# Output products grouped at the head of each attention-and-recurrence step, and four row loads moved to its middle

## The chip, the cores and the metric

One Trainium2 chip, one of its cores. The metric is device time in microseconds (us) from the first to the last instruction of a launch, the median of 3 runs.

## The reference, cut to what matters

Two transformer-like layers run one after the other on a sequence of 2048 tokens of width 1024. The first layer projects the tokens, runs five mixers beside each other (spatial gating, forgetting attention, mLSTM, RWKV-7, memory attention), multiplies each by a gate, and adds a projection of the concatenation to x:

```
mixed = concat([y * silu(z) for y, z in (gating, fox, mlstm, rwkv, memory)])   # 5 x 256 = 1280 columns
x = x + mixed @ w_out                                                          # w_out is 1280 x 1024
```

The second layer projects again and runs a sparse attention and a gated linear recurrence. Only the last third of the first layer matters here: forgetting attention ("fox"), RWKV and gating, and the product with `w_out`.

## The kernel before, in words

The kernel is written by hand, with its own semaphores. It works in stages, one after another. The stage of this change is `fox_rwkv_and_gating` (L1062). Its loop runs 18 steps, k = 0 to 17, one for each tile of 128 tokens and two at the end. Every step is a block with a barrier at its end: all engines stop there and start the next step together.

In step k several pieces of work are laid over each other, each written as generators for the engines:

- `rwkv_front` of tile k: the token shift on DVE (L2465, L2468, L2471), the low-rank gates (PE L2563 to L2568, DVE L2485, ACT L2436, DVE L2489), the cumulative sums (PE L2571 to L2576), exponentials (ACT L2445 to L2447), scaled rows on DVE (L2501 to L2506), their transposes (PE L2582), small products (L2595), and seven levels of a triangular inverse (L2556).
- `rwkv_back` of tile k-1, which carries the recurrent state (PE L2684, L2686, L2691).
- `fox_attend` of tile k: logits of four heads in pieces of 512 keys (PE L1671, DVE L1642), exponentials (ACT L1611), transposes (PE L1695) and the weighted sum (PE L1705). The number of pieces is 1 in steps 0 to 3, 2 in steps 4 to 7, 3 in 8 to 11 and 4 in 12 to 15.
- `fox_prepare` and `sgu_tile` of tile k+1.
- `out_product` of tile k-2 (steps 2 to 15): 60 matmuls of 128x128 by 128x512 (L1417, L1418, L1420), two halves n of the columns, ten row blocks j, and three matmuls for each j. The weight `w_out` was split in a high and a low part and lies in HBM. It comes in slices of 256 KB, two for each j, through five slots of `fox_ow`. The first slice of a j feeds two matmuls (L1417, L1418), the second feeds one (L1420). From step 3 on the first five slices are loaded at the end of the step before (`ahead`).
- `out_turn` of tile k-1, which transposes the finished mixer rows for the next product (L1336).

The order on each engine is set by `together` (L162). A generator yields a place between 0 and 1 before each portion, and the portions of all pieces are issued in the order of their places; equal places go by the order of the pieces. An engine then takes its list strictly in order: an instruction that waits for a semaphore holds all that is behind it. The same holds for the DMA issues on SP, where a refill of a weight slot waits until PE has used the slot. The places that matter for PE at the head of a step, before the change, are:

```
out_product   0.005 + 0.4 n + 0.037 j       (three matmuls)
logits h, p   (0.3 + 2 h + 1.6 p / pieces) / 12
rwkv_back     1/40 (L2684, L2686), 8/40 (L2691)
rwkv_front    6/76 (L2563), 8/76 (L2567), 14/76 (L2571), 20/76 (L2582)
```

So in a step with two pieces PE does the products of j = 0, the first logits piece (0.025), `rwkv_back` (0.025), j = 1, L2563, j = 2, the second logits piece, L2567, j = 3, j = 4, L2571, j = 5, the logits of head 1, L2691, transposes, j = 6, logits, L2582. DVE's list is: L2465, L2468, L2471, the first L1642, the key norms (L2476 to L2482), gating (L641 to L644), `fox_prepare` (L1787 to L1793), the second L1642, L2485, L2489. With four pieces the first L1642 has a place below 3/76 and stands ahead of L2471.

SP issues, from the head of a step on: the store of the last finished rows of x, the load of gate rows z (place 0.02), the first refill of a weight slot, three loads of `mixed` rows (`out_loads`, 0.04), further refills, the load of x rows (512 KB, at slice 10), and at 0.15 the two loads of RWKV rows (L2384 and L2388, 540 KB each).

Of the kernel before, what the change touches and what calls it, by code (L numbers as in the profile page):

```python
# [21 lines left out]
P = 128  # L22
# [1039 lines left out]
def fox_rwkv_and_gating(nc, c, w, proj, mixed, split_d, x_out, raw):  # L1062
# [4 lines left out]
    with ExitStack() as ctx:  # L1067
# [76 lines left out]
        for k in range(TILES + 2):  # L1144
# [20 lines left out]
            with step(nc, names) as (block, s):  # L1165
# [10 lines left out]
                if k < 2:  # L1176
                    branches.append(out_split(ob, s, k))
                elif k < TILES:
                    branches.append(out_product(c, ob, s, k - 2, k > 2))
# [32 lines left out]
OUT_K = MIX1 // P  # L1212
OUT_SLOTS = 5
# [76 lines left out]
def out_part(b, t, j):  # L1290


    if j in OUT_FOX:
        return b.fb.y[:, t % 2].rearrange("p h d -> p (h d)")[:, (j - OUT_FOX[0]) * P:(j - OUT_FOX[0] + 1) * P]
    if j >= 8:
        return b.rb.y[:, t % 2].rearrange("p h d -> p (h d)")[:, (j - 8) * P:(j - 7) * P]
    return b.m[:, j * P:(j + 1) * P]
# [5 lines left out]
def out_loads(b, m, sp, arrived, t):  # L1303
    tok = slice(t * P, (t + 1) * P)
    sp.dma_start(m[:, 0:GW], b.mixed[tok, 0:GW]).then_inc(arrived, 16)
    sp.dma_start(m[:, 2 * GW:3 * GW], b.mixed[tok, 2 * GW:3 * GW]).then_inc(arrived, 16)
    sp.dma_start(m[:, 3 * GW:4 * GW], b.mixed[tok, 4 * GW:5 * GW]).then_inc(arrived, 16)


def out_turn(c, b, s, t, split):  # L1310


    mS, m, bank = b.mS, b.m, b.bank
    at = lambda g: 0.84 + 0.045 * g

    def sync(sp):
        yield 0.75 if split else 0.04
        if split:

            sp.wait_ge(s.os_lo, 4)  # L1320
        out_loads(b, m, sp, s.om_in, t)

    def tensor(pe):
        for g, (j0, n) in enumerate(OUT_GROUPS):
            yield at(g)
            if g == 0:
                pe.wait_ge(s.om_in, 48)
                pe.wait_ge(s.ry_done, 1)
                if t:

                    pe.wait_ge(s.o_added, 2)
            else:

                pe.wait_ge(s.o_lo, g)
            for j in range(n):
                p = pe.transpose(bank[:, j * P:(j + 1) * P], out_part(b, t, j0 + j), c.ident)  # L1336
            p.then_inc(s.o_turned, 1)

    def scalar(act):
        for g, (j0, n) in enumerate(OUT_GROUPS):  # L1340
            yield at(g) + 0.012
            if split and g == 0:

                act.wait_ge(s.os_out0, 64)
                act.wait_ge(s.os_out1, 64)
            act.wait_ge(s.o_turned, g + 1)
            act.activation(mS.hi[:, j0:j0 + n], bank[:, 0:n * P].rearrange("p (k t) -> p k t", t=P), ACT.Copy)\
               .then_inc(s.o_hi, 1)

    def vector(dve):  # L1350
        for g, (j0, n) in enumerate(OUT_GROUPS):
            yield at(g) + 0.022
            dve.wait_ge(s.o_hi, g + 1)
            dve.tensor_tensor(mS.lo[:, j0:j0 + n], bank[:, 0:n * P].rearrange("p (k t) -> p k t", t=P),
                              mS.hi[:, j0:j0 + n].bitcast(F32), ALU.subtract).then_inc(s.o_lo, 1)

    return {"sync": sync, "tensor": tensor, "scalar": scalar, "vector": vector}


def out_product(c, b, s, t, ahead):  # L1360


    tok = slice(t * P, (t + 1) * P)
    mS, x, wr, bank = b.mS, b.x, b.wr, b.bank
    arrived = (s.ow_in0, s.ow_in1, s.ow_in2, s.ow_in3, s.ow_in4)
    slices = [(n, j, a) for n in range(2) for j in range(OUT_K) for a in range(2)]
    halves = x[:].rearrange("p (n c) -> p n c", n=2)
    at = lambda n, j: 0.005 + 0.4 * n + 0.37 * j / OUT_K
    cols = lambda n: slice(n * 512, (n + 1) * 512)

    def sync(sp):
        yield 0.0
        if not ahead:
            for q in range(OUT_SLOTS):
                weights(sp, q, arrived[q])
        if t:
            sp.dma_start(b.x_out[(t - 1) * P:t * P, :], x[:]).then_inc(s.ox_stored, 16)
        for q in range(OUT_SLOTS, len(slices)):
            n, j, a = slices[q - OUT_SLOTS]
            yield at(n, j + 0.5 * a + 0.5)  # L1380
            if q == 2 * OUT_SLOTS:
                if t:
                    sp.wait_ge(s.ox_stored, 16)
                sp.dma_start(x[:], b.x_old[tok, :]).then_inc(s.ox_in, 16)

            sp.wait_ge(s.o_used, q - OUT_SLOTS + 1)
            weights(sp, q, arrived[q % OUT_SLOTS])
        yield at(1, OUT_K) + 0.02
        if t + 3 < TILES:
            sp.wait_ge(s.o_used, len(slices))  # L1390
            for q in range(OUT_SLOTS):
                weights(sp, q, s.ow_ahead)
            yield 1.0
            sp.wait_ge(s.ow_ahead, 16 * OUT_SLOTS)

    def weights(sp, q, signal):
        n, j, a = slices[q]
        sp.dma_start(wr[:, q % OUT_SLOTS].bitcast(F32), b.split_d[OUT_ROWS[j], a, :, cols(n)]).then_inc(signal, 16)

    def landed(pe, q):  # L1400
        if not ahead:
            pe.wait_ge(arrived[q % OUT_SLOTS], 16 * (q // OUT_SLOTS + 1))
        elif q >= OUT_SLOTS:

            pe.wait_ge(arrived[q % OUT_SLOTS], 16 * (q // OUT_SLOTS))

    def tensor(pe):
        for n in range(2):
            for j in range(OUT_K):
                q = (n * OUT_K + j) * 2  # L1410
                yield at(n, j)
                if j == 0 and n == 1:

                    pe.wait_ge(s.o_added, 1)
                landed(pe, q)
                whi, wlo = wr[:, q % OUT_SLOTS], wr[:, (q + 1) % OUT_SLOTS]
                pe.matmul(bank, mS.hi[:, j], whi, start=(j == 0), stop=False)  # L1417
                pe.matmul(bank, mS.lo[:, j], whi, start=False, stop=False).then_inc(s.o_used, 1)  # L1418
                landed(pe, q + 1)
                pe.matmul(bank, mS.hi[:, j], wlo, start=False, stop=(j == OUT_K - 1)).then_inc(s.o_used, 1)  # L1420

    def vector(dve):
        for n in range(2):
            yield at(n, OUT_K) + 0.01
            dve.wait_ge(s.o_used, 2 * OUT_K * (n + 1))
            if n == 0:
                dve.wait_ge(s.ox_in, 16)
            dve.tensor_tensor(halves[:, n], halves[:, n], bank, ALU.add).then_inc(s.o_added, 1)

    return {"sync": sync, "tensor": tensor, "vector": vector}  # L1430


# [137 lines left out]
def fox_attend(c, b, s, proj, k, turns):  # L1570
# [23 lines left out]

    def sync(sp):
        if k + 1 < TILES:
            yield 0.02
            sp.dma_start(b.z[:, (k + 1) % 2], proj[(k + 1) * P + PAD:(k + 2) * P + PAD, B_Z:B_Z + GW])\
              .then_inc(s.z_ahead, 16)
            yield 0.9  # L1600
            sp.wait_ge(s.z_ahead, 16)
# [96 lines left out]
    def weigh(pe, h, p):  # L1698
# [9 lines left out]
        m.then_inc(s.f_weighed, 1)  # L1708

    return {"sync": sync, "scalar": scalar, "vector": vector, "tensor": tensor}  # L1710


# [669 lines left out]
def rwkv_loads(b, sp, arrived, proj, i, free=None):  # L2382

    sp.dma_start(b.x[:, i % 3], proj[i * P + PAD:(i + 1) * P + PAD, D_0:D_0 + D_W]).then_inc(arrived, 16)  # L2384
    if free is not None:

        sp.wait_ge(free, 1)
    sp.dma_start(b.pv[:], proj[i * P + PAD - 1:(i + 1) * P + PAD - 1, D_0:D_0 + D_W]).then_inc(arrived, 16)  # L2388
    return 32
# [6 lines left out]
def rwkv_front(c, B, s, proj, i):  # L2396
# [7 lines left out]
    x = B.x[:, i % 3]  # L2404
# [10 lines left out]

    def sync(sp):
        if i + 1 < TILES:
            yield 0.15
            n = rwkv_loads(B, sp, s.r_ahead, proj, i + 1, s.shifted)
            yield 0.9  # L2420
            sp.wait_ge(s.r_ahead, n)
# [138 lines left out]
    def tensor(pe):  # L2560
# [38 lines left out]
        for l in range(LEVELS):  # L2599
# [7 lines left out]
            if l:  # L2607
# [5 lines left out]
                blocks(pe, l, b2, lambda h: Pm[:, h], lambda h: XT[:, h], [(HIGH, LOW, HIGH)]).then_inc(s.xt_ps, 1)  # L2613

    return {"sync": sync, "scalar": scalar, "vector": vector, "tensor": tensor}


# [1328 lines left out]
```

## Time and profile before

| | us |
|---|---|
| median of 3 runs | 5008.44 (5006.63 to 5010.34) |
| profiled execution, its own time | 5015.02 |
| its span from first to last instruction | 5013.4 |
| TensorE busy in the span | 4250.0 (85%) |
| mean granted clock of TensorE | 0.857 of full speed |
| start of step 3 to the end of step 15 | 1449.4 to about 2490 |

The times of the trace are counted from the start of the span. A step is taken to begin with its L2465, the first work of DVE after the barrier. The granted clock has two levels: 1.00 is 2.4 GHz and 0.50 is 1.2 GHz; a mean between them says how the stretch was divided.

### The profile page before, as it was taken

To read this page: it belongs to the slowest core of one execution; us is meant where nothing else is said; L and a number is where in the kernel's file an instruction comes from. 1 tells how busy PE (TensorE), PEld (TensorE's weight loads), DVE (VectorE), ACT (ScalarE), POOL (GpSimd) and SP (SyncE) were. 2 spreads that over 40 slices of the span, in tenths; PEclk is the share of its full clock that TensorE was granted. 3 is DMA by queue.
4 is the path that set the end of the run, shared out by engine and by line. 5 is a ranking of instruction groups with operands and counts; after the bars stand their busy time and mean duration, and the time that the engine had idled before them with its cause. 6 is when DMAs were issued, how large, how long until landed. Compare 5 with 4: busy or idle time off the path is not lost. (4 is left out here: it accounts for less than half of the span.)

```text
span 5013.4 us, 66174 instructions
## 1 busy us (share of the span) xinstructions
PE 4250.0 (85%) x23522; PEld 3149.5 (63%) x23522; DVE 2656.4 (53%) x5590; ACT 1937.1 (39%) x4022; POOL 732.9 (15%) x755
## 2 busy tenths in 40 slices
PE   7997899985788899989879999977788887877589
PEld 5885777775566666666658888833344444555467
DVE  3113444444566655555411111068889888888546
ACT  3112232323333333333311101034677767767621
POOL 3111111100100000000000000022223333434500
PEclk9998999986588888989889999966578887787789
DMA  5326656664465555454352211210000001010033
GB/s 187 123 108 218 221 201 226 199 214 148 143 215 198 194 172 177 158 173 154 113 183 90 82 66 69 59 60 19 19 20 20 20 20 38 20 39 18 32 136 116
DMA packets 293737, 585.32 MB, mean 117 GB/s; under 512 B 47944, under 2 KB 80364, under 8 KB 293244
## 3 DMA queue, kind: packets, MB, share of 16 engines
q1 hardware_dynamic: 293408, 581.10, 34.1%
q8 instruction: 187, 3.06, 0.3%
q14 instruction: 142, 1.16, 0.1%
HBM read 453.03 MB, written 127.94 MB: 116 GB/s over the span
## 5 line engine op out<-in xcount | busy, mean ns | idle before, releaser
L3051 PE MATMUL ds_big<-ds_ikT,ds_iqT 64*128 64x512 f32 (+3 forms) x608 | 385.2, 767 | 76.3 <-ACT ds_iqT L3028 56.4
L3518 POOL TENSOR_TENSOR ds_E<-ds_bT 128x256 f32<-128x256 f32 x112 | 72.1, 643 | 2410.9 <-ACT ds_bT L3487 2232.1
L301 PE MATMUL g_acc<-g_ws_hi,g_hT_hi 128*128 128x512 f32 (+1 forms) x1024 | 386.9, 378 | 0.0
L302 PE MATMUL g_acc<-g_ws_lo,g_hT_hi 128*128 128x512 f32 (+1 forms) x1024 | 385.3, 376 | 0.0
L303 PE MATMUL g_acc<-g_ws_hi,g_hT_lo 128*128 128x512 f32 (+1 forms) x1024 | 385.2, 376 | 0.0
L529 PE MATMUL mm_big<-mm_gw_hi,mm_ghT_hi 128*128 128x512 f32 (+1 forms) x768 | 322.0, 419 | 30.9 <-PEq L134 30.9
L3107 DVE TENSOR_SCALAR_CACHE_REDUCE ds_seen<-ds_eq,ds_num 128x2048 uint16<-128x2048 uint16 (+13 forms) x224 | 331.3, 1479 | 26.3 <-issue 4.3
L531 PE MATMUL mm_big<-mm_gw_hi,mm_ghT_lo 128*128 128x512 f32 (+1 forms) x768 | 303.2, 395 | 0.0
L530 PE MATMUL mm_big<-mm_gw_lo,mm_ghT_hi 128*128 128x512 f32 (+1 forms) x768 | 302.7, 394 | 0.0
L3147 ACT ACTIVATE ds_signs<-ds_lo,ds_at 128x2048 bf16<-128x2048 uint16 (+13 forms) x224 | 291.3, 1301 | 2.1 <-issue 0.7
L328 DVE COPY g_stage<-g_acc 128x512 f32<-128x512 f32 (+1 forms) x64 | 41.5, 649 | 459.2 <-PE g_acc L303 459.2
L3014 DVE SCALAR_TENSOR_TENSOR ds_score<-ds_rel,ds_iw,ds_score 128x512 f32<-128x512 f32 (+3 forms) x266 | 216.4, 817 | 67.5 <-ACT ds_rel L3035 50.5
L3051 PEld LDWEIGHTS ds_big<-ds_ikT,ds_iqT 64*128 64x128 f32 x608 | 108.4, 235 | 213.8 <-issue 81.2
L347 ACT ACTIVATE g_stage<-g_acc 128x512 f32<-128x512 f32 (+1 forms) x64 | 36.2, 566 | 502.4 <-PE g_acc L303 502.4
L3035 ACT ACTIVATE ds_rel<-ds_big 128x512 f32<-128x512 f32 (+3 forms) x304 | 162.8, 539 | 171.1 <-PE ds_big L3051 94.4
L3626 PEld LDWEIGHTS ds_big<-ds_E 128*128 128x128 f32 x896 | 135.9, 231 | 133.8 <-POOL ds_E L3525 65.9
L303 PEld LDWEIGHTS g_acc<-g_ws_hi,g_hT_lo 128*128 128x128 f32 x1024 | 193.7, 189 | 35.4
L301 PEld LDWEIGHTS g_acc<-g_ws_hi,g_hT_hi 128*128 128x128 f32 x1024 | 193.9, 189 | 35.0
L302 PEld LDWEIGHTS g_acc<-g_ws_lo,g_hT_hi 128*128 128x128 f32 x1024 | 193.9, 189 | 34.8
L3399 PE MATMUL ds_big<-ds_pT,ds_ct 128*128 128x128 f32 x1088 | 168.4, 299 | 50.5 <-ACT ds_pT L3309 50.1
L1627 ACT ACTIVATE fox_pT<-fox_big 128x512 f32<-128x512 f32 (+3 forms) x160 | 85.4, 534 | 325.1 <-PE fox_big L1695 324.9
L1031 PE MATMUL fp_acc<-fp_ws_hi,fp_hT_hi 128*128 128x512 f32 (+1 forms) x528 | 198.1, 375 | 10.4 <-issue 5.3
(550 smaller groups left out, 10117.7 us busy)
## 6 DMA issues: line engine op xcount, KB each, us to landing
fox_ow<-halves SPq DMA_DIRECT2D x600, 256.0 KB, 3.2
mm_ghT_hi<-turned SPq DMA_DIRECT2D x96, 512.0 KB, 4.0
mm_ghT_lo<-turned SPq DMA_DIRECT2D x96, 512.0 KB, 5.1
proj<-g_stage SPq DMA_DIRECT2D x112, 256.0 KB, 2.0
proj<-mm_gstage SPq DMA_DIRECT2D x80, 256.0 KB, 5.0
mm_x<-proj SPq DMA_DIRECT2D x64, 256.0 KB, 3.7
second_raw<-in_w_in SPq DMA_DIRECT2D x56, 256.0 KB, 4.0
proj<-fp_stage SPq DMA_DIRECT2D x48, 256.0 KB, 2.0
```

Source lines behind the costliest of these rows:

```text
L301: pe.matmul(sums, hT.hi[:, k, tile], wt.hi[:, k, 0:width], start=(k == 0), stop=False)
L302: pe.matmul(sums, hT.hi[:, k, tile], wt.lo[:, k, 0:width], start=False, stop=False)
L303: mm = pe.matmul(sums, hT.lo[:, k, tile], wt.hi[:, k, 0:width], start=False, stop=(k == KD - 1))
L529: pe.matmul(sums, b.hT.hi[:, u % 3, k], wt.hi[:, k, 0:width], start=(k == 0), stop=False)
L530: pe.matmul(sums, b.hT.hi[:, u % 3, k], wt.lo[:, k, 0:width], start=False, stop=False)
L531: m = pe.matmul(sums, b.hT.lo[:, u % 3, k], wt.hi[:, k, 0:width], start=False, stop=(k == KD - 1))
L1031: pe.matmul(sums, hT.hi[:, j % 3, n], ws.hi[:, n, at], start=(n == 0), stop=False)
L3014: d = dve.scalar_tensor_tensor(out=score[:, x:x + wd], in0=rel[:, n % 2, 0:wd], scalar=sg, in1=score[:, x:x + wd], op0=ALU.mult, op1=ALU.add)
L3051: pe.matmul(big[:, n % 2, 0:wd], iqT[o, h // 2], b.ikT[o, x:x + wd], start=True, stop=True)\
L3107: dve.tensor_scalar(seen, hi, cand, 0.0, ALU.is_ge, ALU.add, accum_out=count)
L3147: act.activation(signs, lo, ACT.Sign, bias=now, accum_out=sums[:, bit:bit + 1])
L3399: m = pe.matmul(big[:, 5, h * P:(h + 1) * P], b.ct[:, x // P + t], pT[:, (h * NP + p) % 2, t], start=(p == 0 and t == 0), stop=(x + (t + 1 ...
```

## The change

In steps 3 to 15 the first eight matmuls of `out_product` (all of j = 0 and j = 1, and two of j = 2) get places below 0.001, ahead of everything else on PE. They use the five slices that are loaded already. The ninth follows at 0.025, behind the first logits piece and `rwkv_back`; the other seven j of the first half are spread from 0.08 to 0.38. In all steps the third matmul of a j gets a place of its own, a little behind the first two. A refill of a slot is issued 0.004 behind the use of the slot. The store of x rows goes behind the first five refills, the load of x rows to slice 15. The loads for the next step move: `mixed` rows from 0.04 to 0.44, gate rows z from 0.02 to 0.5, the two RWKV loads from 0.15 to 0.55. No arithmetic is added or removed.

```
@@ out_turn, sync
-        yield 0.75 if split else 0.04
+        yield 0.75 if split else 0.44
@@ out_product
-    at = lambda n, j: 0.005 + 0.4 * n + 0.37 * j / OUT_K
+    def at(n, j, a=0):
+        if n == 0 and j < 3 and ahead:
+            return 0.0002 * j if (j, a) != (2, 1) else 0.025
+        if n == 0 and ahead:
+            return 0.08 + 0.3 * (j - 3 + 0.4 * a) / (OUT_K - 3)
+        return 0.005 + 0.4 * n + 0.37 * (j + 0.4 * a) / OUT_K
@@ out_product, sync
-        if t:
-            sp.dma_start(b.x_out[(t - 1) * P:t * P, :], x[:]).then_inc(s.ox_stored, 16)
         for q in range(OUT_SLOTS, len(slices)):
             n, j, a = slices[q - OUT_SLOTS]
-            yield at(n, j + 0.5 * a + 0.5)
-            if q == 2 * OUT_SLOTS:
+            yield at(n, j, a) + 0.004
+            if q == OUT_K and t:
+                sp.dma_start(b.x_out[(t - 1) * P:t * P, :], x[:]).then_inc(s.ox_stored, 16)
+            if q == OUT_K + 5:
                 if t:
                     sp.wait_ge(s.ox_stored, 16)
                 sp.dma_start(x[:], b.x_old[tok, :]).then_inc(s.ox_in, 16)
@@ out_product, tensor
                 pe.matmul(bank, mS.lo[:, j], whi, start=False, stop=False).then_inc(s.o_used, 1)
+                yield at(n, j, 1)
                 landed(pe, q + 1)
@@ fox_attend, sync
-            yield 0.02
+            yield 0.5
@@ rwkv_front, sync
-            yield 0.15
+            yield 0.55
```

## Rows read from the trace of the kernel before

**Rows 1.** The page, part 2: the span in 40 slices.
```profile
PEclk9998999986588888989889999966578887787789
```
**Rows 2.** Stretches, 20 us each: length, busy PE, PEld, DVE, ACT, POOL, PEclk, DMA, GB/s.
```profile
1515.40:1535.40 20.00, 18.67 (x54) 13.59 (x55) 12.19 (x29) 10.50 (x24) 0.00 (x0) 0.59 0.79 274
1590.20:1610.20 20.00, 18.57 (x68) 12.72 (x68) 15.28 (x38) 11.36 (x26) 0.00 (x0) 0.76 0.83 281
...
1892.10:1912.10 20.00, 20.00 (x55) 14.07 (x56) 13.05 (x31) 9.69 (x19) 0.00 (x0) 0.54 0.68 230
...
2142.10:2162.10 20.00, 18.82 (x58) 12.83 (x59) 13.45 (x33) 9.88 (x18) 0.00 (x0) 0.67 0.73 246
2230.90:2250.90 20.00, 19.05 (x68) 13.31 (x69) 14.28 (x36) 9.97 (x18) 0.00 (x0) 0.73 0.74 247
2316.50:2336.50 20.00, 18.36 (x73) 13.07 (x73) 15.19 (x38) 10.55 (x19) 0.00 (x0) 0.83 0.83 285
```
**Rows 3.** Stretches of step 12 between changes of the clock, columns as in rows 2.
```profile
2142.10:2152.70 10.60, 10.57 (x28) 7.39 (x29) 7.81 (x16) 4.69 (x8) 0.00 (x0) 0.50 0.59 198
2152.80:2159.50 6.70, 5.55 (x27) 3.68 (x26) 5.03 (x17) 2.72 (x6) 0.00 (x0) 1.00 0.85 287
2159.60:2169.70 10.10, 10.10 (x34) 6.96 (x34) 4.25 (x13) 5.24 (x14) 0.00 (x0) 0.50 0.56 200
```
**Rows 4.** Timeline of PE in step 5 (start, us, engine, line, tiles, idle before).
```profile
1591.16 0.63 PE L1420 MATMUL fox_big<-fox_ow,fox_mS_hi 128*128 128x512 f32 x1
1591.59 1.91 PE L1671 MATMUL fox_big<-second_raw,fox_q 65*128 65x512 f32 x2
1593.29 0.63 PE L2684 MATMUL fox_big<-fox_S,fox_XT 128*128 128x128 f32 x2
...
1595.71 0.77 PE L1417 MATMUL fox_big<-fox_ow,fox_mS_hi 128*128 128x512 f32 x1
...
1602.96 0.70 PE L2571 MATMUL fox_big<-fox_wa,consts_sb 128*128 128x256 f32 x2
```
**Rows 5.** Stretches from L2571 to L2582 in steps 5 and 14, columns as in rows 2.
```profile
1602.96:1611.46 8.50, 6.73 (x35) 4.83 (x35) 4.54 (x14) 5.50 (x17) 0.00 (x0) 1.00 0.95 347
2331.17:2339.50 8.33, 8.33 (x48) 6.09 (x49) 5.24 (x16) 6.95 (x18) 0.00 (x0) 1.00 0.79 288
```
**Rows 6.** Timeline of DVE in step 5.
```profile
1594.62 0.69 DVE L1642 CUSTOM_DVE_ANT_0 fox_L<-fox_big,consts_sb 128x512 f32<-128x512 f32 x1
...
1600.99 0.69 DVE L2485 TENSOR_TENSOR fox_wa<-fox_big,fox_par 128x512 f32<-128x512 f32 x1 [0.31 <-PE fox_big L2568]
```
**Rows 7.** Timeline of step 14, DVE and then PE.
```profile
2319.91 0.69 DVE L1642 CUSTOM_DVE_ANT_0 fox_L<-fox_big,consts_sb 128x512 f32<-128x512 f32 x1 [0.38 <-PE fox_big L1671]
...
2320.53 1.25 DVE L2471 TENSOR_TENSOR fox_x<-fox_x,fox_pv 128x1056 f32<-128x1056 f32 x1
...
2329.21 0.68 DVE L2485 TENSOR_TENSOR fox_wa<-fox_big,fox_par 128x512 f32<-128x512 f32 x1
...
2331.17 0.70 PE L2571 MATMUL fox_big<-fox_wa,consts_sb 128*128 128x256 f32 x2 [1.60 <-DVEq L2491]
```
**Rows 8.** Timeline of PE: the first L2582 of steps 4, 5, 9, 12, 13, 14.
```profile
1539.60 1.06 PE L2582 MATMUL fox_big<-consts_sb,fox_tl 128*128 128x128 f32 x4
...
1611.46 0.60 PE L2582 MATMUL fox_big<-consts_sb,fox_tl 128*128 128x128 f32 x4
...
1916.89 0.66 PE L2582 MATMUL fox_big<-consts_sb,fox_tl 128*128 128x128 f32 x4
...
2170.88 0.60 PE L2582 MATMUL fox_big<-consts_sb,fox_tl 128*128 128x128 f32 x4
...
2254.79 0.60 PE L2582 MATMUL fox_big<-consts_sb,fox_tl 128*128 128x128 f32 x4
...
2339.50 0.60 PE L2582 MATMUL fox_big<-consts_sb,fox_tl 128*128 128x128 f32 x4
```
**Rows 9.** Tile fox_ow over steps 2 to 15: idle time (us, times) of PE and its weight loads.
```profile
  DMA fox_ow<-halves: 46.8, 53
```

## Prediction

> **What bounds the kernel now.** I first read the line of the granted clock on the page [rows 1]. The stage of the change lies in slices 11 to 20, where the digits fall to 5 and 6 between stretches of 8 and 9: the clock drops at the end of every step, when PE runs out of work before the barrier, and comes back some way into the next. Then I cut out the first 20 us of single steps [rows 2]. PE is busy for 18.4 to 20 of them, so PE is what the head of a step runs on, but the mean clock is 0.54 in step 9, 0.59 in step 4, 0.76 in step 5 and 0.83 in step 14. As there are two levels, a mean m says that 40(1-m) us went at the lower one: 18.4, 16.4, 9.6 and 6.8 us. I take steps 8, 10 and 11 to be like step 9, steps 3, 6 and 7 like 5, and 15 like 13.
>
> The third view is step 12, cut where its clock changes [rows 3]. It goes 10.6 us low, then 6.7 us at full, and falls again for 10.1 us. In the 6.7 us PE was busy for only 5.55, in the 10.1 us behind them all the time. So a clock that is up falls again inside a head when PE starves there. What such a fall costs: L2582, the first PE work that needs the whole gate chain, starts 28.8 us into step 12 and 23.9 us into step 13, which had no second fall [rows 8], counted from the start of its stretch [rows 2]. That is 4.9 us for 10.1 us of low clock, the half that doubled durations give. Behind L2582 I take PE as filled, so what is gained or lost there I carry to the end of the step.
>
> The fourth view is what PE waits for in that chain. In step 14, the one with the earliest rise, PE stood idle for 1.60 us before L2571, until DVE released it [rows 7].
>
> **The change, part by part.** Nothing is computed more or less. Of 60 matmuls in a step, eight come first instead of three, and two more than before lie ahead of L2582.
>
> *The eight products.* At the low clock one starts every 0.43 us (1591.16 to 1591.59) [rows 4], so eight take 3.4 us with no wait between, for their five slices are loaded a step ahead. That is the densest start a head can have. No row shows how soon the clock follows such a start. Bounds: at once (below 3 us), or not before the 9.6 us of step 5. I take 4.2 us, as PE goes on with the first logits without a stop.
>
> *PE then runs ahead.* For step 5: the two matmuls of the first logits piece took 1.7 us low (1591.59 to 1593.29), `rwkv_back` 2.4 (to 1595.71) [rows 4]. From 4.2 us on they take half: logits done at 4.7, `rwkv_back` at 5.9, the ninth product at 6.1, L2563 and the rest of the list up to L2568 at about 8.7, the products of j = 4 and 5 (six, 1.3 us) at 10.0. There PE has nothing left before L2571.
>
> *DVE does not get faster.* Its first L1642 waits for the first logits piece, which now comes behind five more products: 4.9 us into step 5 instead of 4.4. From there to L2485 its list runs almost without a gap (a single wait of 0.31) [rows 6], so L2485 starts at about 11.0 instead of 10.8, and L2571 at 13.0 instead of 12.8 [rows 4]. So PE stands for 3 us at full clock, nearly twice the 1.60 us of step 14. In step 14 the first L1642 stands ahead of L2471 [rows 7], and a start at 4.9 instead of 3.4 us holds up the shift by 1.5 us. L2571 then comes between 14.7 (DVE makes up for all of it in later waits for logits) and 16.2; I take 15.2. For step 9, with three logits pieces, I take 13.5, between step 5's two and step 14's four.
>
> *So the clock falls a second time.* I expect this in most steps at 14 to 15 us, after the stand before L2571. From L2571 to L2582 PE has 6.7 us of work in step 5 and 8.3 us in step 14, both at full clock [rows 5]. For step 9 I take 8.3 less one logits piece at full (0.9), 7.4. Each is 0.2 us less after the change, one product moved out. How long the second low stretch lasts: 10.1 us is the nearest row [rows 3], a bound above; below, 6 us. I take 8, because the list behind L2571 (logits, `rwkv_back`, transposes) has little to wait for.
> - Step 5: 1.2 us at full from 13.0 to 14.2, then 8 us low do 4.0, and the last 1.3 at full: L2582 at 23.5, against 21.3 [rows 8]. Less 0.4 us for two products already done: 1.8 us lost.
> - Step 9: 0.7 at full, 4.0 low, 2.5 at full: 24.7, less 0.4, against 24.8: 0.5 us gained.
> - Step 14: low from 15.2 on, 4.0, then 4.1 at full: 27.3, less 0.4, against 23.0: 3.9 us lost. Steps 13 and 15: 3.0 lost. Step 12 (28.8 before): 1.9 gained. Step 4 (24.2 before, also fallen twice): 1.1 gained.
>
> Sum: lost 4 x 1.8 + 3.9 + 2 x 3.0 = 17.1; gained 4 x 0.5 + 1.9 + 1.1 = 5.0; net 12.1 us. Heads with one and the same start saw their clock rise after anything from 6.8 to 18.4 us, so the early rise will not come in all of them: I count 10 of 13 steps and leave the others as they are, 9.3 us lost.
>
> *The loads.* On SP, the store of x, z and three `mixed` loads no longer stand ahead of the first refills, and the RWKV rows no longer run into the refills of the first half. PE and its weight loads waited 46.8 us for slices in steps 2 to 15 [rows 9], both counted, so the gain is at most half, 23 us. But much of it lies in heads where PE would stand for DVE anyway. In the middle the same 1.1 MB meet the refills of the second half, at full clock, and can cost as much. Their users (place 0.84 and the next step) are far off, nothing waits for the loads themselves. I take a gain of 2 us, with both ends at 10.
>
> The sum is 9.3 - 2 = 7.3 us on the profiled execution of 5015.0 us, itself 6.6 us above the median. Carried to the median: 5008.4 + 7.3, about **5016 us**.
>
> **Rivals.**
> - *A, the clock holds.* If PE's stand does not bring it down, L2582 comes at 13.0 + 6.5 = 19.5 in step 5, 13.5 + 7.2 = 20.7 in step 9, 15.2 + 8.1 = 23.3 in step 14. With the 0.4 us, gains of 2.2 (four steps), 4.5 (four), 0.1, 1.0 (two), 5.9 and 5.1: 39.9 us, in 10 of 13 steps 31, with the loads 33: 4975. For it: steps 13 and 14 had stands and kept their clock. Against: their stands were half as long, and step 12 fell. The Trainium skill ("TensorE: Matmul & The Clock Gate", section "Why this matters for your kernels") says to keep the engine busy without a break to reach the full clock; by that alone the dense start would pay as in A. The same page, section "HAM oscillation", describes a kernel that starts slowly again after each wait, and by it the forecast holds. The trace agrees with the second in step 12.
> - *B, slower: the second low stretch is long.* If it lasts as in step 12 or longer, say 11 us, each of 13 steps loses another 1.5 us, 15 in 10 steps: 5031. It decides from about 9 us on. For it: step 12 itself, where PE was full and the clock still low.
> - *C, the dense start raises nothing early.* Then the heads are as before, with three products more ahead of L2563 (1.3 us low) that fill later stands: 5008, within 3 us of before.
>
> **How the numbers follow.** Forecast 0.40, A 0.25, B 0.20, C 0.15. The bound below is A less part of its heads, 4982, the bound above B with a few us for the loads, 5036. Two runs of this kernel can differ by 0.2%, 10 us, without a change; that is what "same" means. Faster: A and a little of the forecast and C, 0.30. Same: most of the forecast and C, 0.37. Slower: B and the part of the forecast above 5018, 0.33. The forecast and C together, the likeliest sign, span 4999 to 5024.
>
> **What would show it.** In the heads of the changed kernel: eight matmuls of `fox_ow` at 0.43 us; the clock up by about 4 us in ten steps; L2571 idle for 3 us with DVE as releaser; stretches of 0.50 again from 14 us on; the first L2582 later than before in steps 13 to 15. If PEclk over 20 us is above 0.85 in most steps, A is right. If L2571 starts well before 13 us, my reading of DVE's list is wrong. If PE waits for `fox_ow` in the middle of a step, the loads were costed too low.

## The result, and the profile after

The changed kernel takes 4977.58 us (median of 4 runs, 4973.13 to 4981.78) beside 5009.39 us for the kernel before on the same chip: a ratio of 0.994 [0.9922, 0.9957] (in brackets the 95% interval). It is faster by some 30 us; the forecast of 5016 us and its range, which began at 4982, did not hold it. The profiled execution takes 4980.74 us, its span is 4979.1 us.

Line numbers behind `out_product` are 7 or 8 higher in the changed kernel: L1417, L1418, L1420 are L1424, L1425, L1428; L1671 is L1679, L2563 is L2571, L2571 is L2579, L2582 is L2590, L2491 is L2499.

The line of the granted clock of the page, which answers to [rows 1]:
```profile
PEclk9998999996589898989899999966578887788789
```
Four digits differ from [rows 1]: an 8 became a 9 in slices 9, 13, 15 and 21. The 6 and the 5 in slices 10 and 11 are the same in both kernels and lie ahead of step 2; a slice of 125 us is longer than a step, so this line can't show what happens inside a head, the first 20 us of a step. The stretches of 20 us at the head of steps 4, 5, 9, 12, 13 and 14, columns as in [rows 2]:
```profile
1510.80:1530.80 20.00, 17.94 (x91) 13.25 (x91) 15.51 (x40) 12.28 (x30) 0.00 (x0) 0.92 0.75 240
1578.20:1598.20 20.00, 18.53 (x79) 13.53 (x80) 15.43 (x39) 11.54 (x27) 0.00 (x0) 0.81 0.66 224
1875.80:1895.80 20.00, 18.61 (x87) 13.08 (x87) 16.62 (x42) 12.17 (x27) 0.00 (x0) 0.91 0.72 237
2113.80:2133.80 20.00, 16.85 (x58) 11.90 (x59) 13.35 (x33) 9.86 (x18) 0.00 (x0) 0.76 0.66 210
2202.90:2222.90 20.00, 17.09 (x58) 12.02 (x59) 13.45 (x33) 9.93 (x18) 0.00 (x0) 0.76 0.64 210
2291.90:2311.90 20.00, 17.29 (x58) 12.01 (x59) 13.60 (x33) 9.98 (x18) 0.00 (x0) 0.76 0.63 211
```
Step 9 went from 0.54 to 0.91 and does 87 matmuls in its first 20 us instead of 55. Step 14 went the other way, from 0.83 to 0.76. With 40(1-m) us low in a stretch of mean m, as in the prediction, the heads of steps 3 to 15 have 111 us at the lower level instead of 165.

Steps 10, 11 and 12, cut where the clock changes, as in [rows 3] (10 and 12 in three parts, 11 in two; "low" is the lower of the two levels):
```profile
1953.40:1957.90 4.50, 4.48 (x10) 3.21 (x11) 4.16 (x5) 3.30 (x5) 0.00 (x0) 0.50 0.45 136
1957.90:1968.10 10.20, 8.88 (x43) 5.93 (x41) 7.99 (x23) 3.93 (x10) 0.00 (x0) 1.00 0.82 275
1968.10:1975.00 6.90, 6.90 (x23) 5.27 (x23) 3.31 (x11) 3.96 (x12) 0.00 (x0) 0.51 0.37 128
2035.40:2039.80 4.40, 4.37 (x9) 3.14 (x10) 4.17 (x5) 3.19 (x4) 0.00 (x0) 0.50 0.42 134
2039.80:2055.40 15.60, 14.50 (x73) 9.88 (x73) 12.11 (x36) 8.76 (x24) 0.00 (x0) 1.00 0.79 258
...
2113.80:2118.30 4.50, 4.50 (x10) 3.21 (x11) 2.91 (x4) 3.15 (x3) 0.00 (x0) 0.50 0.47 145
2118.30:2128.60 10.30, 7.62 (x36) 4.83 (x34) 8.66 (x23) 2.15 (x7) 0.00 (x0) 1.00 0.88 266
2128.60:2138.80 10.20, 9.73 (x31) 7.63 (x31) 4.25 (x14) 5.84 (x13) 0.00 (x0) 0.50 0.21 78
```
In step 12 the low start is 4.5 us instead of 10.6, but the second low stretch is still there, as long as before. Step 10 falls a second time too; step 11, whose head is the same work, keeps its clock. PE's timeline, the head of step 5, a product of j = 5 in step 6, and the L2579 of steps 9, 12 and 14, as in [rows 4, 7]:
```profile
1578.17 0.77 PE L1424 MATMUL fox_big<-fox_ow,fox_mS_hi 128*128 128x512 f32 x1 [2.35 <-PEq L134]
1578.73 0.63 PE L1425 MATMUL fox_big<-fox_ow,fox_mS_lo 128*128 128x512 f32 x1
...
1581.29 0.63 PE L1425 MATMUL fox_big<-fox_ow,fox_mS_lo 128*128 128x512 f32 x1
1581.72 1.38 PE L1679 MATMUL fox_big<-second_raw,fox_q 65*128 65x512 f32 x2
...
1587.58 0.40 PE L1428 MATMUL fox_big<-fox_ow,fox_mS_hi 128*128 128x512 f32 x1
1589.45 0.79 PE L1424 MATMUL fox_big<-fox_ow,fox_mS_hi 128*128 128x512 f32 x1 [1.47 <-DMA fox_ow<-halves]
...
1591.07 1.22 PE L2579 MATMUL fox_big<-fox_wa,consts_sb 128*128 128x256 f32 x2
...
1658.31 0.79 PE L1424 MATMUL fox_big<-fox_ow,fox_mS_hi 128*128 128x512 f32 x1 [1.83 <-DMA fox_ow<-halves]
...
1888.66 0.70 PE L2579 MATMUL fox_big<-fox_wa,consts_sb 128*128 128x256 f32 x2 [0.50 <-DVEq L2499]
...
2129.07 1.22 PE L2579 MATMUL fox_big<-fox_wa,consts_sb 128*128 128x256 f32 x2 [3.15 <-DVEq L2499]
...
2306.86 1.22 PE L2579 MATMUL fox_big<-fox_wa,consts_sb 128*128 128x256 f32 x2 [2.71 <-DVEq L2499]
```
The eight products are there at 0.43 us each, and PE does run ahead and then stands, that is, sits idle until what it waits for is there. In steps 5 and 6 it stands for a slice, before the first product of j = 5 (1.47 and 1.83 us); in step 9 for 0.50 us, in steps 12 and 14 for about 3 us for DVE. The first L2590 of steps 4, 5, 9, 12, 13, 14, as in [rows 8]:
```profile
1528.93 0.66 PE L2590 MATMUL fox_big<-consts_sb,fox_tl 128*128 128x128 f32 x4
...
1597.49 0.60 PE L2590 MATMUL fox_big<-consts_sb,fox_tl 128*128 128x128 f32 x4
...
1895.84 0.66 PE L2590 MATMUL fox_big<-consts_sb,fox_tl 128*128 128x128 f32 x4
...
2141.87 0.60 PE L2590 MATMUL fox_big<-consts_sb,fox_tl 128*128 128x128 f32 x4
2230.70 0.60 PE L2590 MATMUL fox_big<-consts_sb,fox_tl 128*128 128x128 f32 x4
2319.52 0.60 PE L2590 MATMUL fox_big<-consts_sb,fox_tl 128*128 128x128 f32 x4
```
In the step it comes at 18.1, 19.3, 20.0, 28.1, 27.8 and 27.6 us, instead of 24.2, 21.3, 24.8, 28.8, 23.9 and 23.0. So the gain sits mostly in the steps whose clock holds. Steps 13 and 14 lose 3.9 and 4.6 us, and steps 3, 6 and 7, which fall for 13.6 us or more, lose 1.6 to 3.5. Steps 3 to 15 together, up to the first work of DVE in step 16, took 1039.6 us before and take 1021.8: 17.7 of the 34.3 us between the two profiled executions. The other 16.6 us lie in stages that the change does not touch (and in steps 0 to 2), whose time differs from run to run: the part behind step 15 took 2509 to 2532 us in the profiles of this study.

### The profile page after: what moved, and what is told of

It is laid out like the page before. It is cut to its first block and busy times, and to the rows that moved or that the text cites. A ratio compares the mean times of both kernels' runs of the same rounds, so it can differ in the third digit from the quotient of the medians.

```text
span 4979.1 us, 66174 instructions
## 1 busy us (share of the span) xinstructions
PE 4215.4 (85%) x23522; PEld 3122.5 (63%) x23522; DVE 2660.2 (53%) x5590; ACT 1936.3 (39%) x4022; POOL 735.7 (15%) x755
```

## The experiments

Two theories stood at first. C: the gain is the early rise of the clock in the heads. L: it is the loads, by way of the slices. The first runs take the change apart and repeat both kernels. "Low in the heads" below is the time at the lower clock in the first 20 us of steps 3 to 15, and "slice waits" PE's waits for slices in those steps. Both come from one profiled execution of each kernel, which can lie at either end of the spread of its runs; the ratios come from all its runs.

**The heads alone** (transfers at their old places):
```
@@ out_turn, sync
-        yield 0.75 if split else 0.44
+        yield 0.75 if split else 0.04
@@ out_product, sync
+        if t:
+            sp.dma_start(b.x_out[(t - 1) * P:t * P, :], x[:]).then_inc(s.ox_stored, 16)
         for q in range(OUT_SLOTS, len(slices)):
...
-            if q == OUT_K and t:
-                sp.dma_start(b.x_out[(t - 1) * P:t * P, :], x[:]).then_inc(s.ox_stored, 16)
-            if q == OUT_K + 5:
+            if q == 2 * OUT_SLOTS:
@@ fox_attend, sync
-            yield 0.5
+            yield 0.02
@@ rwkv_front, sync
-            yield 0.55
+            yield 0.15
```


> The eight products and the places of the first half as changed, all loads where they were before. Theory C (the clock's early rise in the heads is the gain): within 5 us of the changed kernel, 4972 to 4983; mean granted clock over the first 20 us of steps 3 to 15 between 0.75 and 0.82 on average, against 0.68 before. Theory L (the gain is that refills of the weight slots no longer meet other loads): little of the gain is left, 5000 to 5012.

Measured: 5009.33 us, ratio 1.0021 [1.0001, 1.0041]. No gain: C by itself falls. The clock of the heads did rise as C expected (a mean of 0.77 in the first 20 us), but it fell again in steps 3 to 9 and 12 to 14, and the slice waits were 21 us against 13 in the changed kernel. The profiled execution was the fastest of its six (4981.12 us), yet its steps 3 to 15 took 1037.3 us, 15 more than in the changed kernel.

**The loads alone**: the lines marked - above in the kernel before, in place of those marked +, its products left where they were.

> The loads as changed, products at their old places. Theory C: 5000 to 5010, mean clock of the heads as before (0.65 to 0.71). Theory L: most of the gain, 4975 to 4990, with the heads' clock as before.

Measured: 4998.93 us, 0.999 [0.9969, 1.0012]. No gain either: L by itself falls. In its profile the clock of steps 8 to 11 comes up at about 18 us or later, as in the kernel before.

**Both kernels again.**

> The changed kernel once more, for its spread. Both theories: 4972 to 4984. The stages outside steps 0 to 15, whose code is the same, took 14 us less in the profile of the changed kernel; if that was chance of the clock, they are within 10 us of before in this profile and on the other side as easily.

> The kernel before once more, for its spread: 5004 to 5015, ratio 1.000 within 0.002. Mean clock over the first 20 us of steps 3 to 15 again 0.66 to 0.70 on average, with second falls in other steps than 4 and 12 if they are chance.

Measured: the changed kernel 4982.58 us, 0.9954 [0.9933, 0.9974]; the kernel before 5011.05 us, 1.0015 [0.9993, 1.0038]. The gain is real, and it needs both parts. Steps 3 to 15 took 1022.0 us in the changed kernel again, but 1063.8 in the kernel before (1039.6 in its first profile; this execution was the slowest of its ten): it is the heads of the kernel before that vary.

Neither C nor L, as they stood, allows for two parts that gain nothing alone. A new theory, still called C, puts both together: the early rise pays only where PE does not stand later in the head, because a stand brings the clock down again; transfers that delay the slices make such stands. The next runs try the stand itself, and which transfers matter.

**The stand filled.** Twelve matmuls on `mixed` data, into a bank that is overwritten behind them:
```
+        yield 13.5 / N
+        for _ in range(12 if i >= 3 else 0):
+            pe.matmul(b0, B.spare[:, 0], B.spare[:, 0:4].rearrange("p k t -> p (k t)"), start=True, stop=True)
         yield 14 / N
         pe.wait_ge(s.la_done, 1)
```


> The changed kernel with twelve more 128x512 products on TensorE, into a bank that is overwritten behind them, in the stand just before the product of the block's own mask sums that waits for VectorE (line 2579 of the changed kernel), in steps 3 to 15. Nothing is left out. Theory C (the second fall of the clock in a head follows this stand of TensorE): with the stand filled, the low time in the first 20 us of steps 3 to 15 falls from about 110 us to under 60, the first product of the other half (line 2590) comes at about 23.3 us in step 14 instead of 27.6 and at 20 in steps 6 and 7 instead of 24.5, and the time is 4945 to 4962 us. Rival R (the fall does not hang on the stand): the low time stays over 95 us and the time within 4975 to 4985. Rival O (the extra products run past the time at which VectorE is done): line 2579 comes over 1 us later than 15.0 in step 14 and the time is 4985 to 5000.

Measured: 4969.99 us, 0.993 [0.9907, 0.9954]. PE's timeline in step 12 of this kernel (its L2583 is L2579):
```profile
2132.68 0.40 PE L1426 MATMUL fox_big<-fox_ow,fox_mS_lo 128*128 128x512 f32 x1
2132.92 2.89 PE L2580 MATMUL fox_big<-fox_mS_hi 128*128 128x512 f32 x12
2135.65 0.39 PE L1429 MATMUL fox_big<-fox_ow,fox_mS_hi 128*128 128x512 f32 x1
2136.31 0.70 PE L2583 MATMUL fox_big<-fox_wa,consts_sb 128*128 128x256 f32 x2 [0.27 <-DVEq L2500]
```
The heads of its steps 12, 13 and 14:
```profile
2121.20:2141.20 20.00, 19.73 (x85) 14.22 (x86) 14.58 (x37) 10.30 (x20) 0.00 (x0) 0.89 0.66 211
2206.70:2226.70 20.00, 19.78 (x85) 14.51 (x86) 14.68 (x37) 10.42 (x20) 0.00 (x0) 0.90 0.64 211
2293.10:2313.10 20.00, 19.98 (x87) 14.31 (x87) 15.22 (x38) 10.81 (x21) 0.00 (x0) 0.92 0.62 211
```
L2583 starts hardly earlier (at 15.1 us in step 12 against 15.3, at 14.6 in step 14 against 15.0), yet the mean clock goes from 0.76 to 0.89 and more: all three second falls are gone, the only thing changed being that PE works in the stand. L2590 (L2594 here; the expectations call it the first product of the other half, but it is the first of the transposes behind the gate chain) comes at 23.3, 23.3 and 22.9 us instead of 28.1, 27.8 and 27.6, as C expected. The low in the heads fell to 79 us only, and the time stayed above C's range and below O's, for what O named happened in other steps: in steps 3 to 7 the twelve ran past DVE's end and L2583 came at 15.2 to 17.2 us instead of 12.0 to 13.3.

**The shift first:**
```
-                yield at_logits(h, p) + 0.4 * pitch
+                yield max(at_logits(h, p) + 0.4 * pitch, 0.0401)
```


> The changed kernel with VectorE's first group of mask logits of a step moved behind the shift of the rwkv rows, nothing left out. Theory D (in steps 12 to 15 the logits in front of the shift hold up the sums that line 2579 waits for): line 2579 comes at about 13.5 us in steps 12 to 14 instead of 15.0, the stand of TensorE before it is shorter by as much, and the second fall is gone in at least one of them; 4964 to 4976 us. Rival E (the sums wait for something else, or the logits moved back hold up a later wait by as much): line 2579 stays within 0.4 us of 15.0 or the first product of the other half stays at 27.6; 4977 to 4987 us.

Measured: 4993.37 us, 0.9964 [0.9946, 0.9981], outside both. L2579 came at 14.1 and 14.4 us in steps 12 and 13, so 1.1 and 0.7 us earlier, where D expected 1.5; the stand before it was 1.1 us shorter in both (2.02 and 1.80 us). The fall went in step 13 alone, and the clock of step 14 did not rise at all before 19.6 us. So a shorter stand took away one of two falls, and from one profile it can't be said what step 14 missed.

**Which transfers.** Of the lines of the first diff, the first run here takes back only those of `out_turn`, `fox_attend` and `rwkv_front`, the second only those of `out_product`:

> The changed kernel with the loads of rwkv, gate and mixed rows back at their old places: of the transfers only the store and the read of the x rows stay moved. Theory X (the x rows' store, at the head of SyncE's queue in front of the weight slices, is what made the heads alone gain nothing): 4976 to 4986 us, TensorE's waits for weight slices in steps 3 to 15 at about 13 us as in the changed kernel. Theory W (it is the rows' loads, which share the DMA engines with the slices in the first fifth of a step): 5000 to 5012 us, those waits at about 20 us and the second fall in steps 3 to 9 as with the heads alone.

> The changed kernel with the store and the read of the x rows back at their old places: of the transfers only the loads of rwkv, gate and mixed rows stay moved. Theory X: 5000 to 5012 us, TensorE's waits for weight slices in steps 3 to 15 at about 20 us. Theory W: 4976 to 4986 us, those waits at about 13 us. If each alone stays near 4980, the heads need only one of the two out of the way; if each alone is near 5005, they need both.

Measured: with x 5005.33 us, 0.999 [0.9971, 1.001], slice waits 20.5 us; with the rows 4990.96 us, 0.9968 [0.9954, 0.9982], slice waits 6.9 us. The first is what W expected; the second lies between the ranges of X and W, but clear of no gain. That is W in the main: it is the rows' loads that have to leave the first fifth. Whether moving the x rows adds a little (0.9968 against 0.994 to 0.9954 in the changed kernel, intervals that overlap) is not shown. The low in the heads is 152 us with x and 119 with the rows. PE in step 5 with the rows' loads at their old places:
```profile
1597.12 0.50 PE L1424 MATMUL fox_big<-fox_ow,fox_mS_hi 128*128 128x512 f32 x1 [0.96 <-DMA fox_ow<-halves]
1597.46 0.40 PE L1425 MATMUL fox_big<-fox_ow,fox_mS_lo 128*128 128x512 f32 x1
1598.93 0.79 PE L1428 MATMUL fox_big<-fox_ow,fox_mS_hi 128*128 128x512 f32 x1 [1.08 <-DMA fox_ow<-halves]
1599.53 1.05 PE L2579 MATMUL fox_big<-fox_wa,consts_sb 128*128 128x256 f32 x2
```
and with these loads moved:
```profile
1594.97 0.50 PE L1424 MATMUL fox_big<-fox_ow,fox_mS_hi 128*128 128x512 f32 x1 [0.16 <-DMA fox_ow<-halves]
1595.31 0.40 PE L1425 MATMUL fox_big<-fox_ow,fox_mS_lo 128*128 128x512 f32 x1
1595.73 0.49 PE L1428 MATMUL fox_big<-fox_ow,fox_mS_hi 128*128 128x512 f32 x1
1597.91 0.70 PE L2579 MATMUL fox_big<-fox_wa,consts_sb 128*128 128x256 f32 x2 [1.69 <-DVEq L2499]
```
In the first, waits of 0.96 and 1.08 us for slices, and the second low stretch begins at 11.8 us; the 0.79 and 1.05 us of the last two rows are already at the lower clock. In the second it begins at 14.9 us, behind the stand for DVE.

**Extra products fitted to the stands.** The changed kernel once more beside them; then twelve in steps 12 to 14 and five in 8 to 11; then these with four and three in steps 3 to 7; then the same in the heads alone:
```
+        yield 12.2 / N
+        for _ in range(4 if 3 <= i < 8 else 0):
...
+        yield 13.5 / N
+        for _ in range(12 if 12 <= i < 15 else 5 if 8 <= i < 12 else 3 if 3 <= i < 8 else 0):
...
```


> The changed kernel once more, beside the three that follow, on their chip. Every theory: 4974 to 4986 us, and steps 12 to 14 with the second fall at 14 to 15 us and the first product of the other half at 27.6 to 28.1.

> The changed kernel with the extra products fitted to the stands seen in it: twelve in steps 12 to 14 (stands of 2.7 to 3.2 us, 12 x 0.23 us), five in steps 8 to 11 (about 1.0 us), none in the others. Nothing left out. Theory C: steps 12 to 14 take 85.6, 86.3 and 87.1 us as with twelve everywhere, instead of 89.1, 89.0 and 91.8; step 10 loses its fall too (82.0 to 78.7); together 14 us less than the changed kernel on the same chip: 4960 to 4970. Rival R (the gain seen with twelve everywhere is a chance of the clock in other stages): within 5 us of the changed kernel on this chip.

> As the run with extra products in the late steps, and in steps 3 to 7 four more in front of the product of the sixth slice pair, which waits 0.8 us for its slice, and three in front of line 2579. Theory C: the falls at 10 to 11 us in steps 6 and 7 go too, some 4 us each: 4950 to 4964. Rival O (there the extra products cover a wait for a transfer that ends no earlier and delay the product behind it): steps 3 to 7 each 0.5 to 1.5 us longer than in the changed kernel where that had no fall, 4962 to 4975.

> The products' places of the change with all transfers at their old places, which gained nothing (1.0021 of the kernel before), and the same extra products as in the fitted run. Theory C (the old transfers cost what they cost by way of stands after which the clock falls): the low time in the first 20 us of steps 3 to 15 falls from 121 to 152 us to under 90, time 4970 to 4988. Theory T (they cost by the waits for slices themselves, or the rows' own stages): waits for slices stay at about 20 us, time 4996 to 5010.

| | us | ratio | steps 3 to 15 | low in the heads | slice waits |
|---|---|---|---|---|---|
| changed kernel | 4986.15 | 0.9949 [0.9927, 0.997] | 1021.5 | 105 | 15.2 |
| late steps filled | 4968.05 | 0.992 [0.9892, 0.9948] | 1010.8 | 94 | 8.7 |
| all fitted | 4954.90 | 0.9901 [0.9871, 0.9931] | 991.7 | 65 | 7.3 |
| heads alone, fitted | 4958.84 | 0.9899 [0.9874, 0.9924] | 997.2 | 68 | 8.0 |

Both fillings of the changed kernel lie in the ranges that C gave; in the profile of the second, only the heads of steps 8 and 9 still fall, for 3.4 us.

The starts of steps 12, 13, 14 and 15 (the first work of DVE) in the changed kernel of this set, and then in the fitted one:
```profile
2108.12 1.26 DVE L2473 TENSOR_TENSOR fox_pv<-fox_pv,fox_x 128x1056 f32<-128x1056 f32 x1 [0.39 <-PEq L134]
2196.75 1.26 DVE L2473 TENSOR_TENSOR fox_pv<-fox_pv,fox_x 128x1056 f32<-128x1056 f32 x1 [0.39 <-PEq L134]
2285.42 1.26 DVE L2473 TENSOR_TENSOR fox_pv<-fox_pv,fox_x 128x1056 f32<-128x1056 f32 x1 [0.39 <-PEq L134]
2377.13 1.26 DVE L2473 TENSOR_TENSOR fox_pv<-fox_pv,fox_x 128x1056 f32<-128x1056 f32 x1 [0.39 <-PEq L134]
```
```profile
2090.45 1.26 DVE L2474 TENSOR_TENSOR fox_pv<-fox_pv,fox_x 128x1056 f32<-128x1056 f32 x1 [0.39 <-PEq L134]
2173.88 1.26 DVE L2474 TENSOR_TENSOR fox_pv<-fox_pv,fox_x 128x1056 f32<-128x1056 f32 x1 [0.39 <-PEq L134]
2260.01 1.26 DVE L2474 TENSOR_TENSOR fox_pv<-fox_pv,fox_x 128x1056 f32<-128x1056 f32 x1 [0.39 <-PEq L134]
2346.70 1.26 DVE L2474 TENSOR_TENSOR fox_pv<-fox_pv,fox_x 128x1056 f32<-128x1056 f32 x1 [0.39 <-PEq L134]
```
Steps 12 to 14 take 269.01 us in the first and 256.25 in the second: 12.8 us for matmuls that compute nothing. The four profiles with the eight products ahead and these steps filled have 256.2 to 259.0 us, the changed kernel in its three 269.0 to 269.9, and the kernel before 262.1 and 264.7. Steps 3 to 7 together go from 355.6 to 340.4 us, as C expected and against O (only step 4 got longer). The last row of the table settles the interaction. With the stands filled, the heads alone, with every transfer at its old place, gain as much as the fitted change: 0.9899, better than C expected and against T. So the rows' loads had cost what they cost mainly through stands and the clock behind them: steps 3 to 15 took 15.5 us more in the heads alone than in the changed kernel, and 5.5 more once both are filled. The two fitted kernels are the fastest of all, and can't be told apart; the interval of the heads alone, fitted, lies just clear of the changed kernel's, the other one overlaps it a little.

**The kernel before, filled.** Open was whether the extra products alone do it; the same lines in the kernel before:

> The kernel before, with none of the change, and the extra products of the fitted run in front of its own L2571. Theory C (the extra products only keep what the eight early products bring): in steps 8 to 11 the clock still comes up at about 18 us, since the heads start as before, and five extra products there cost 2 us each at the low clock; in steps 12 to 14 a second fall goes away where there was one; 4990 to 5015 us. Rival F (the extra products alone bring the whole gain, the change's heads are not needed): 4950 to 4975 us.

Measured: 5003.26 us, 0.999 [0.9972, 1.0008]. The heads of its steps 8 to 11:
```profile
1800.50:1820.50 20.00, 20.00 (x57) 14.20 (x57) 13.01 (x31) 8.61 (x15) 0.00 (x0) 0.53 0.69 238
1883.30:1903.30 20.00, 19.99 (x57) 14.19 (x58) 13.05 (x31) 8.81 (x16) 0.00 (x0) 0.55 0.66 230
1965.30:1985.30 20.00, 20.00 (x57) 13.82 (x58) 13.15 (x31) 8.78 (x15) 0.00 (x0) 0.56 0.64 221
2049.70:2069.70 20.00, 20.00 (x51) 13.35 (x52) 13.31 (x31) 8.91 (x15) 0.00 (x0) 0.53 0.67 215
```
Full of work and at the lower clock for 18 us, as in the kernel before [rows 2]. Without the eight early products the extra ones gain nothing; steps 3 to 15 took 1057.8 us, between the two profiles of the kernel before. Both are needed: the eight to raise the clock, and work in the stands to keep it.

## Why the prediction was wrong, point by point

- *What bounds the kernel, the eight products, PE runs ahead*: right. The products take 0.43 us each. The clock is up after 3.1 to 5.5 us where 4.2 was taken.
- *"the digits fall to 5 and 6"* in slices 11 to 20 [rows 1]: misread. The 6 and the 5 stand in slices 10 and 11, and from slice 12 to 20 there are only 8s and 9s. That the clock is low at the end of a step holds all the same: in the kernel before it is low in the last 1.0 us of step 3 and the last 4.3 of step 5, and at the end of all the others.
- *"I count 10 of 13 steps"* for the early rise: too few. It came in all 13 heads of the first profile, and in 12 and 13 of the two others.
- *DVE does not get faster*: right. L2579 was put at 13.0, 13.5 and 15.2 us in steps 5, 9 and 14, and came at 12.9, 12.9 and 15.0.
- *"PE stands for 3 us" and "So the clock falls a second time. I expect this in most steps"*: **the step that failed.** It is right for steps 12 to 14: stands of 2.7 to 3.2 us for DVE, falls at 14.2 to 14.8 us, L2590 at 27.6 in step 14 (27.3 was forecast). Elsewhere PE did not stand like that. The forecast had the products of j = 4 and 5 done at 10.0 us in step 5 and put their wait for slices at nothing. In the trace the first product of j = 5 waited for its slice in all of steps 3 to 9, 0.64 to 1.83 us long, and PE then came to L2579 with at most 0.7 us to wait for DVE; in steps 10 and 11 that wait was 1.26 and 1.02 us, in step 15 0.29.
- *"at 14 to 15 us, after the stand before L2571"*, the same step: the clock fell in nine heads, but only in four where the forecast had it. Steps 4, 9, 11 and 15 had no second fall. Steps 3, 5, 6, 7 and 8 fell at 9.9 to 12.3 us, inside that wait for a slice or up to 0.3 us behind it, and before L2579: for 13.6 us or more in steps 3, 6 and 7, for 3.4 us in 5 and 8. With the wait for DVE fell step 10, 1.4 us behind it and for 6.9 us, and steps 12 to 14, inside it and for 10.2. So the forecast's loss did not come: L2590 stood at 20.0 us in step 9 against a forecast of 24.7, in steps 8 to 11 together 13.9 us earlier than before where 0.4 was forecast, and at 21.1 in step 15, where 3 us of loss had been written down. What makes one head fall and the next not is open.
- *Rival A* (no fall) held in steps 4, 9, 11 and 15, and the forecast's own path in steps 10 and 12 to 14. By its own sign, a clock above 0.85 in most steps, A falls: four heads of 13 show it. That its 4975 us lie close to the 4977.58 measured is luck: A has 31 us from the heads and 2 from the loads, and the two profiles show 17.7 us in steps 3 to 15 and 16.6 elsewhere.
- *"What is gained or lost there I carry to the end of the step"*: too small, by these two profiles. Summed over the 13 steps, L2590 came at 307.9 us before and at 299.1 after, a gain of 8.8, and the steps gained 17.7; of the other 9 us, 0.4 in each step had been counted, 5.2 in all.
- *Rival B* (a second low stretch of 11 us in all heads) fell: stretches of 10.2 to 13.7 us do occur, but in six of the 13 heads. *Rival C* fell: the dense start raises the clock.
- *The loads, "a gain of 2 us"*: near for the loads alone (0.999), wrong as a term of a sum. With the heads changed, the loads at their old places cost the whole gain (1.0021 against 0.994 to 0.9954), and with the stands filled the times show no cost (0.9899 against 0.9901). So adding heads and loads as separate terms was the second mistake. The forecast had named a sign for it, PE waiting for `fox_ow` in the middle of a step, and that came.
- *"Two runs of this kernel can differ by 0.2%, 10 us"*: too narrow. The runs of the kernel before differ by up to 1%, as the last section shows.

PE's and its weight loads' waits for slices, from which that term came, did not even fall in the changed kernel; over steps 2 to 15 they stand at this, against 46.8 us in [rows 9]:
```profile
  DMA fox_ow<-halves: 57.0, 53
```

The Trainium skill, "TensorE: Matmul & The Clock Gate", section "HAM oscillation — how this bites in real kernels", advises for products of few rows to do all of a tile's work before PE waits for a transfer, or to pad the rows, so that the clock stays up; of extra products in a wait for VectorE it does not speak. The filled runs here agree with its aim: work in place of the wait kept the clock and saved 12.8 us in three steps.

## What to carry to other kernels

Where the profile shows an engine that is full and at the lower clock, look first at the start of the stretch (here eight products of 128x128 by 128x512 in a row were followed by full clock 3.1 to 5.5 us into the step) and then at the first stand behind it, and fill that stand with anything harmless, fitted to its length. Don't carry a fall or a rise of the clock seen in one step to all others; cost it as a chance for each. Parts of a change that act on the same clock need not add: two that gain nothing alone can gain together, so cost them together.

## What was not expected of the hardware

A busy PE did not bring the clock up by itself. The kernel before had PE busy for 20.00 of 20 us in step 9 at a mean clock of 0.54, with logits on 65 rows, `rwkv_back` and products in turn; eight products of 128x128 by 128x512 in a row are followed by full clock in the same place.

The same work can fall or not. Steps 10 and 11 of the changed kernel came to L2579 at 13.3 and 13.2 us after waits of 1.26 and 1.02 us, and only step 10 fell, at 14.7 us; so it did, at 14.8, in the two other profiles of this kernel, where step 11 did not fall there either (in one of them it fell earlier, at 11.2 us, for 3.4). What decides is open. The same page of the Trainium skill, section "What's actually happening", says that one kernel starts with a different number of slow matmuls from run to run; the trace agrees in that like work met unlike clocks.

A profile of one execution therefore has a spread that the work, always the same, does not explain. 85 runs of the kernel before took 4983 to 5034 us; the nine with a mean clock of 0.854 or less took 5016 to 5034, the four at 0.864 or more 4983 to 4997.
